# Two blocks in one kernel: the order of the opening loads, the place of the first reciprocal, and the first two feed forward tiles

**Trace summary.** One profiled execution on the slowest core, in us unless ns is written; L12 is line 12 of the kernel. 1 busy time (PEld: TensorE's weight loads), 2 busy tenths in 40 slices (PEclk: granted clock), 3 DMA queues, 4 the chain that ended last, 5 costly groups with the idle time before them and its releaser, 6 DMA issues.

```text
span 2813.5 us, 35912 instructions
## 1 busy us (share of the span) xinstructions
PE 2660.8 (95%) x12743; PEld 2118.3 (75%) x12743; DVE 1805.8 (64%) x3275; ACT 942.5 (34%) x1217; POOL 837.3 (30%) x542
## 2 busy tenths in 40 slices
PE   4999899999899899999999999999999999899997
PEld 2455345599877789999999887699877877588875
DVE  5853756699899688888888898640127533460532
ACT  2324223333377332333333222453233233322221
POOL 2100001155300144444444322244221244244442
PEclk8999999999999999999999999999999999999999
DMA  9511334333255899999999888223624432122221
GB/s 338 184 56 60 106 114 174 127 125 120 82 201 201 283 330 335 333 327 334 326 332 332 300 304 309 99 81 115 106 86 145 151 112 90 60 91 97 97 90 60
DMA packets 194826, 507.36 MB, mean 180 GB/s; under 512 B 31184, under 2 KB 83440, under 8 KB 192672
## 3 DMA queue, kind: packets, MB, share of 16 engines
q1 hardware_dynamic: 145136, 322.02, 34.1%
q0 software_dynamic: 49584, 184.04, 18.1%
HBM read 456.78 MB, written 49.22 MB: 180 GB/s over the span
## 4 chain that ended last, share of the span: by engine, by line
PE 63%; issue 16%; DVE 12%; POOL 5%; DMA 2%; ACT 1%; DVEq 1%; POOLq 0%; ACTq 0%
PE psum L1660 18%; PE psum L1962 14%; PE psum L1647 12%; PE psum L546 6%; PE psum L531 6%; POOL l_r L875 5%; DVE arena L2010 3%; DVE arena L2007 2%; DVE look_oh L2007 2%; DVE arena L2014 1%; PE psum L1387 1%; DVEq L2010 1%; PE psum L1969 1%; DVE arena L2353 1%; DVE arena L2354 1%
## 5 line engine op out<-in xcount | busy, mean ns | idle before, releaser
L900 ACT ACTIVATE arena<-psum 128x512 f32<-128x512 f32 (+8 forms) x474 | 320.3, 687 | 1118.0 <-PE psum L1647 345.4
L2007 DVE TENSOR_TENSOR arena<-arena 128x384 f32<-128x384 f32 (+8 forms) x399 | 306.1, 773 | 500.0 <-ACT arena L900 269.0
L1660 PE MATMUL psum<-e_r,e_r 128*128 128x512 f32 x2304 | 541.4, 393 | 10.5 <-DVE e_r L2007 10.5
L875 POOL TENSOR_TENSOR l_r<-arena,l_r 128x1024 fp32r<-128x1024 f32 x144 | 351.0, 2438 | 660.1 <-ACT l_r L490 660.1
L1647 PE MATMUL psum<-e_r,e_r 128*128 128x384 f32 x2048 | 532.8, 341 | 4.4 <-ACT arena L900 2.4
L1660 PEld LDWEIGHTS psum<-e_r,e_r 128*128 128x128 f32 x2304 | 434.8, 189 | 99.8 <-issue 7.7
L900 ACT ACTIVATE e_r<-arena 128x1024 fp32r<-128x1024 f32 x256 | 270.2, 1057 | 375.2 <-PE psum L1660 339.5
L1647 PEld LDWEIGHTS psum<-e_r,e_r 128*128 128x128 f32 x2048 | 364.7, 188 | 15.3 <-POOL l_r L845 6.2
L1647 PE MATMUL psum<-e_r,l_r 128*128 128x384 f32 x1024 | 343.9, 336 | 0.0
L859 POOL DMA_INDIRECT arena<-in_down_rows,arena x128 | 160.2, 1251 | 435.1 <-DMA scratch_early<-arena 198.6
L859 POOL DMA_INDIRECT arena<-in_up,arena x128 | 164.0, 1281 | 251.5 <-DVE arena L2488 123.1
(11 more groups left out here) (231 smaller groups left out, 3313.2 us busy)
## 6 DMA issues: line engine op xcount, KB each, us to landing
arena<-in_down SPq DMA_DIRECT2D x128, 512.0 KB
arena<-in_up SPq DMA_DIRECT2D x128, 512.0 KB
arena<-in_w_ada POOLq DMA_DIRECT2D x48, 512.0 KB, 6.4
scratch_gates<-arena SPq DMA_DIRECT2D x12, 2048.0 KB, 7.3
arena<-scratch_gates SPq DMA_DIRECT2D x32, 768.0 KB
arena<-in_w_in SPq DMA_DIRECT2D x44, 512.0 KB, 3.2
arena<-in_w_query SPq DMA_DIRECT2D x16, 512.0 KB, 3.2
arena<-in_w_glu SPq DMA_DIRECT2D x16, 512.0 KB, 3.2
```

The costliest lines, as they stand in the source:

```text
L875: nc.gpsimd.tensor_tensor(rr(lo, 1024, "l"), reg(RING + q % NSLOT * SLOT, 1024), rr(hi, 1024, "l").bitcast(F32), ALU.subtract).then_inc(S[ ...
L900: do(sc.activation(out, in_, f, **kw), sem)
L1660: last = mm(bank(2 * tt_ + hf), rr(w__ + tt_ * P, P), rr(x__ + hf * 512, 512), start=(first and n == 0), stop=(final and n == 2))
L2007: do(v.tensor_tensor(out, a, b, op), sem)
```

**Timings so far.**

| what | value |
|---|---|
| median of 3 runs | 2816.12 us (2812.34 to 2822.29) |
| the profiled execution | 2815.15 us, span 2813.5 us |
| TensorE matmuls busy | 2660.8 us (95%) |
| VectorE busy | 1805.8 us (64%) |
| ScalarE busy | 942.5 us (34%) |
| GpSimd busy | 837.3 us (30%) |
| DMA, mean over the span | 180 GB/s |
| one w_ada tile or in-projection weight tile | 512.0 KB |
| one tile of x | 256.0 KB |
| consts, params, w16, dtal | 695.5, 112.0, 128.0 and 16.0 KB |

**Computes.**

```python
c_act = jax.nn.silu(c)
mod = (c_act @ w_ada[l] + b_ada[l]).reshape(Bsz, N_MOD, D_MODEL)      # 6 x 1024 values
shift_m, scale_m, gate_m, shift_f, scale_f, gate_f = [mod[:, i] for i in range(N_MOD)]
h = modulate(rmsnorm(x, norm_mix[l]), shift_m, scale_m)               # x / rms * g * (1 + scale) + shift
proj = h @ w_in[l]
...
h = h + rmsnorm_2(mixed @ w_out[l], g_mix_post[l])
hn = rmsnorm_2(h, g_ffn_pre[l])
f = jnp.square(jax.nn.relu(hn @ w_ff1[l])) @ w_ff2[l]                 # 1024 -> 4096 -> 1024
h = h + rmsnorm_2(f, g_ffn_post[l])
```

**Patch.** The tile of ones is no longer a part of the constants that are loaded; VectorE sets it. Constants, parameters and the two small tensors move from GpSimd's queue to SyncE's, behind x, and w_ada tiles 8 to 15 follow them there into buffers of their own (`ADB`), so that GpSimd's refills begin with tile 16. The first four weight tiles wait for 12 and 16 modulation rows in place of 6. VectorE takes the reciprocal of the first norm after six rows, where it took it after twelve, and the square of the last norm's gain comes after row 15; its root on ScalarE comes behind the first modulation. In the feed forward the first two tiles are made together: piece k of tile 0, then piece k - 1 of tile 1.

```diff
@@ -68,7 +68,7 @@
 
 CONST = {}
 _at = 0
-for _n, _w in [("ident", P), ("causal", P), ("ones", P), ("swap", P), ("iota", P), ("iota16", 16), ("mask64", T2),
+for _n, _w in [("ident", P), ("causal", P), ("swap", P), ("iota", P), ("iota16", 16), ("mask64", T2),
                ("invcnt", POOL_G * 16), ("cidx", NB), ("cmask", NB), ("kk", SB + 1), ("sgn", 1),
                ("nsgn", 1)]:
     CONST[_n] = (_at, _w)
...
@@ -281,7 +289,7 @@
             return ap.broadcast_to(shape)
 
         ident = con("ident")
-        ones = con("ones")
+        ones = sb("all_one", [P, P])[:, :]
         causal = con("causal")
 
 
...
@@ -304,6 +312,8 @@
         HST = X
         BTOK = X + 3072
         ADA = POOLU
+        ADB = Z + 8 * T - 8 * 1024
+        assert ADB >= CONV
         CACT = YMIX
 
         HHI, HLO = R0, R0 + KT * TD
...
@@ -498,8 +508,14 @@
             if first:
                 for k in range(KT):
                     sp.dma_start(reg(X + k * T, T), io["xT"][k * P:(k + 1) * P, :]).then_inc(S[f"x_in{k}"], 16)
-                sp.wait_ge(S["mod_done"], S.base("mod_done") + 6)
+                sp.dma_start(par[:, :], io["params"]).then_inc(S["small_in"], 16)
+                sp.dma_start(cst[:, :], io["consts"]).then_inc(S["small_in"], 16)
+                sp.dma_start(w16[:, :], io["w16"]).then_inc(S["small_in"], 16)
+                sp.dma_start(dtal, io["dtal"].broadcast_to([P, 32])).then_inc(S["dtal_in"], 16)
+                for m in range(8):
+                    sp.dma_start(reg(ADB + m * 1024, 1024), io["w_ada"][8 + m]).then_inc(S[f"ada_b{m}"], 16)
                 for s in range(NSLOT):
+                    sp.wait_ge(S["mod_done"], S.base("mod_done") + (12 if s < 2 else 16))
                     sp.dma_start(reg(RING + s * SLOT, n), src[s]).then_inc(S[f"w_in{s}"], 16)
             with sp.Fori(1 if first else 0, nt * parts // NSLOT) as i:
                 for s in range(NSLOT):
...
@@ -795,11 +811,7 @@
             pool.dma_start(reg(CACT, D), io["c"].broadcast_to([P, D])).then_inc(S["c_in"], 16)
             for m in range(8):
                 pool.dma_start(reg(ADA + m * 1024, 1024), io["w_ada"][m]).then_inc(S[f"ada_in{m}"], 16)
-            pool.dma_start(cst[:, :], io["consts"]).then_inc(S["small_in"], 16)
-            pool.dma_start(par[:, :], io["params"]).then_inc(S["small_in"], 16)
-            pool.dma_start(w16[:, :], io["w16"]).then_inc(S["small_in"], 16)
-            pool.dma_start(dtal, io["dtal"].broadcast_to([P, 32])).then_inc(S["dtal_in"], 16)
-            with pool.Fori(1, 6) as i:
+            with pool.Fori(2, 6) as i:
                 for m in range(8):
 
                     alone("mod_done", i * 8 + (m - 7))
...
@@ -911,8 +923,6 @@
             act_(tick[:, 7:8], reg(CACT, 1), ACT.Sqrt, scale=0.0, bias=1.0)
             wait("ss1", 1)
             norm_root(RS[:, 0:T], bank(7), "rt1")
-            wait("g_sq", 1)
-            act_(g_sq, g_sq, ACT.Sqrt)
 
             def modulated(shift0, sem, done):
                 for k in range(KT):
...
@@ -920,6 +930,8 @@
                     h = reg(H + k * T, T)
                     act_(h, h, ACT.Identity, "~" + done, scale=gsc[:, k:k + 1], bias=mod[:, shift0 + k:shift0 + k + 1])
             modulated(0, "xr", "h_ready")
+            wait("g_sq", 1)
+            act_(g_sq, g_sq, ACT.Sqrt)
             wait("pads", 1)
 
             def conv_in(m):
...
@@ -1386,7 +1398,7 @@
             def T_(out, in_, n):
                 return nc.tensor.transpose(out, in_, cst[0:n, 0:n])
 
-            pe.wait_ge(S["small_in"], S.base("small_in") + 48)
+            pe.wait_ge(S["ones_set"], S.base("ones_set") + 1)
 
             def ssd_diag(h):
 
...
@@ -1453,6 +1465,7 @@
 
             for k in range(KT):
                 square_tok(H, 7, "sq1", k, "ss1")
+            pe.wait_ge(S["small_in"], S.base("small_in") + 48)
             in_part(pe, 0, 0, KT, lambda k: w_("h_ready", k + 1))
             for c in range(NCH):
                 for k in range(KT):
...
@@ -1978,10 +1991,32 @@
                     square_sum("sq7", t - 1, "ss7")
             square_sum("sq7", 7, "ss7")
             drained("out2")
+            def split_pair(name, ready):
+
+                def part(t, k):
+                    hi, lo = hi_lo(t)
+                    xh, xl_ = xh3(k), xl(k)
+                    for n, (w__, x_) in enumerate(((hi, xh), (hi, xl_), (lo, xh))):
+                        last = mm(bank(2 * t), rr(w__ + k * P, P, "l"), x_[:, META:T2], start=(k == 0 and n == 0),
+                                  stop=(k == 7 and n == 2))
+                    if k == 7:
+                        last.then_inc(S["unit_done"], 1)
+
+                pe.wait_ge(S["l_lo"], S.base("l_lo") + su[name] + 2)
+                pe.wait_ge(S["bank_free"], S.base("bank_free") + tiles[name] + 2)
+                for k in range(KT):
+                    ready(k)
+                    part(0, k)
+                    if k:
+                        part(1, k - 1)
+                part(1, 7)
+
             for n, half in enumerate("ab"):
                 for t in range(16):
-                    split_tile("ff1" + half, t, lambda k: (xh3(k), xl(k)),
-                               (lambda k: w_("hn_split", k + 1)) if n == 0 and t == 0 else None)
+                    if n == 0 and t == 0:
+                        split_pair("ff1a", lambda k: w_("hn_split", k + 1))
+                    elif n or t > 1:
+                        split_tile("ff1" + half, t, lambda k: (xh3(k), xl(k)))
                     if n == 0 and t == 1:
                         pe.wait_ge(S["rt7"], S.base("rt7") + 1)
                         for k in range(KT):
...
@@ -2017,6 +2052,7 @@
                 return reg(off, a * b).rearrange("p (a b) -> p a b", a=a)
 
 
+            v.memset(ones, 1.0).then_inc(S["ones_set"], 1)
             v.memset(tick[:, 0:1], 0.0).then_inc(S["bank_free"], 4)
             v.memset(tick[:, 1:2], 0.0).then_inc(S["g_mm"], GB)
             v.memset(tick[:, 2:3], 0.0).then_inc(S["g_evac"], GB)
...
@@ -2029,19 +2065,23 @@
             wait("cact", 1)
 
             def mod_row(n):
-                wait(f"ada_in{n % 8}", 16 * (n // 8 + 1))
-                do(v.tensor_tensor_reduce(out=reg(CACT + 1024, D), in0=reg(ADA + (n % 8) * 1024, D), in1=reg(CACT, D),
+                if 8 <= n < 16:
+                    wait(f"ada_b{n - 8}", 16)
+                else:
+                    wait(f"ada_in{n % 8}", 16 * max(n // 8, 1))
+                do(v.tensor_tensor_reduce(out=reg(CACT + 1024, D), in0=reg((ADB if 8 <= n < 16 else ADA) + (n % 8) * 1024, D),
+                                          in1=reg(CACT, D),
                                           scale=1.0, scalar=0.0, op0=ALU.mult, op1=ALU.add,
                                           accum_out=mod[:, n:n + 1]), "mod_done")
-            for n in range(12):
+            for n in range(6):
+                mod_row(n)
+            wait("rt1", 1)
+            do(v.reciprocal(RS[:, 0:T], RS[:, 0:T]))
+            for n in range(6, 16):
                 mod_row(n)
             wait("small_in", 48)
             tt(g_sq, pr("norm_final"), pr("norm_final"), ALU.mult)
             ts(g_sq, g_sq, EPS, None, ALU.add, sem="g_sq")
-            wait("rt1", 1)
-            do(v.reciprocal(RS[:, 0:T], RS[:, 0:T]))
-            for n in range(12, 16):
-                mod_row(n)
             b_ada = pr("b_ada")
             tt(mod[:, 0:16], mod[:, 0:16], b_ada[:, 0:16], ALU.add)
 
```

More of the change, by code:

```diff
@@ L127 @@
     "pe_5": [("acol_mm", 1), ("s5_ymm", 8)],
+    "dma_2": [("ada_b0", 16), ("down_in0", 512)],
+    "dma_3": [("ada_b1", 16), ("down_in1", 512)],
+    "dma_4": [("ada_b2", 16), ("down_in2", 512)],
+    "dma_5": [("ada_b3", 16), ("down_in3", 512)],
+    "dma_6": [("ada_b4", 16), ("up_in0", 512)],
+    "dma_7": [("ada_b5", 16), ("up_in1", 512)],
+    "dma_8": [("ada_b6", 16), ("g_in0", 256)],
+    "dma_9": [("ada_b7", 16), ("g_in1", 256)],
     "dma_1": [("g_stored0", 96), ("T_in", 1024)],
@@ L2798, in constants @@
     put("causal", n[:, None] <= n[None, :])
-    put("ones", 1.0)
     sw = np.zeros((P, P))
```

**Estimate beforehand.** TensorE was taken to wait on VectorE's chain in the opening and on its inputs in the first feed forward tile, setting the pace around both. Gains of 3.6 + 4.2 = 7.8 us led to 2808.3 us, range 2803 to 2814 us.

**Effect.** About level: a run takes 0.39% less time than it did.

| | median us | runs |
|---|---|---|
| before | 2820.45 | 9 |
| changed | 2808.96 | 9 |

The ratio of the two is 0.9961 (95% interval 0.9950 to 0.9973): 11.0 us less, 7.6 to 14.1. The profiled execution of the changed kernel took 2808.96 us, with a span of 2807.3 us.

What follows compares the result with a forecast made beforehand.

Steps and rivals of the forecast that it cites:

- a gain within 0.3%: Whole kernel: time within 0.3% of before, chance 0.51; faster by over 0.3% had 0.44, slower 0.05.
- a head start that reaches the end: After the opening: TensorE sets the pace around it, so the 3.6 us gained there should reach the end.
- the last rows at half rate: Opening: refills on the other queue make the second block's last three or four rows take about 2.6 us each.
- a start at 42.5 us: Opening: last row near 40 us, then 0.8, 0.7 and 1 us of work before TensorE starts; gain 3.6 us.
- The slower case of the forecast: Second block and first weights land after 46 us, third feed forward tile waits for its weight split: about 2826 us, chance 0.05.
- the two feed forward tiles together bring 4.2 us: Feed forward: tile 1's 24 matmuls (5.9 us) fit tile 0's idle gaps except the last two pieces (1.5 us).
- The sum: Feed forward: 5.9 us of tile 1, less 1.5 us for its last two pieces and a little for low clock: about 4.2 us.

**Why the time came out inside the forecast, and which steps of it missed.**

**Two causes, and some luck in the number.** The measured gain of the whole change is 11.0 us of 2820 (ratio 0.9961, 0.9950 to 0.9973). It comes from an opening in which VectorE's modulation rows no longer wait for their loads, so that TensorE starts 5.84 us earlier, and from two feed forward tiles made together, which shortens their stretch by 3.5 us in the profiles. With the new opening but these tiles one after the other the kernel took 4.5 us less (1.7 to 7.6); with the old opening and the tiles together 7.9 us less (5.1 to 10.7). The forecast was 2808.3 us (2803 to 2814): 2816.12 us, the median of three runs of the kernel before, less 3.6 us for the opening and 4.2 us for the tiles. Over nine runs the kernel before took 2820.45 us and the changed kernel 2808.96. So the forecast began 4.3 us too low and had a gain of 7.8 us instead of 11.0, and that the two errors nearly cancel is luck. It held a gain within 0.3% for likelier (0.51) than a larger one (0.44); it was 0.39%.

**The main cause in the opening: VectorE no longer waits for row 8.** The rows are multiplies of 1.23 us, each with one tile of w_ada, and the first in-projection matmul needs sixteen of them, 0 to 15. In the kernel before, VectorE sat idle for 7.65 us ahead of row 8, as its load was issued only at 24.15 us, once the constants had landed, and stood behind the weights. In the changed kernel tiles 8 to 15 follow the constants directly, and no row from 6 to 15 waits. The first in-projection matmul started at 46.1, 47.3 and 48.1 us in three profiles with the old opening, and at 40.3 and 41.3 us in two with the new one: 4.8 to 7.8 us. The 4.5 us that the new opening took off by itself agree with a head start that reaches the end, as forecast, though the lower end of the interval is 1.7 us. In the two profiles of before and after, 3.5 us of it are lost on the way (2364.9 us from this matmul to the feed forward's reciprocal, then 2368.3), 2.5 of them in a stretch of 309.8 us (307.3 before) that took 309.3 and 309.4 us in two more profiles with the old opening.

**It takes the parts of the opening together.** With the weights put back ahead of tiles 8 to 15 the first matmul started at 46.5 us; with the reciprocal put behind row 15 at 45.0 us; with GpSimd's refills issued at 25.01 us, in place of 29.43 us and later, at 44.5 us, against 40.3 us. With the weights ahead or the refills early, the DMA, which moves about 410 GB/s, carried something else while rows 8 to 15 were wanted; with the reciprocal put last VectorE waited 1.60 us for row 6, refills set in sooner, and the last rows came 2.57 us apart. The ones on chip are what lets the reciprocal stand early: TensorE summed the squares from 10.58 us on, where it had waited until 23.43 us for the loaded ones. That part was read from the traces and not undone by itself.

**Forecast: the last rows at half rate, a start at 42.5 us, 3.6 us gained. This step missed.** It expected GpSimd's refills to share the DMA with the last three or four of rows 8 to 15. The mechanism exists: with refills issued at 25.01 us, rows came 2.56 us apart, and the two queues moved 2.05 and 2.03 MB in 10 us. The Trainium skill, in "DMA: Bandwidth & Descriptors", section "Queues, rings and completion order", says that each DMA engine takes turns between the queues that have work, packet by packet; the trace agrees as far as the shares go, with 2.56 us a row under sharing against 1.27 us without. What failed is when it sets in. The forecast let the refills share from the ninth row on. The first was issued at 29.43 us, but from 25 to 32 us all of the DMA's 2.87 MB were of SyncE's queue, which carried rows 8 to 15 as one block, and by 32.25 us less than 0.2 of the block's 4.2 MB were still to come. So no row was late, and the start came 2.2 us earlier than forecast. Sharing fell on the weights instead, which landed at 40.2 us, just as the first input was ready. The slower case of the forecast, with weights later than 46 us and a third feed forward tile that waits for its weight split, did not come: that tile follows the sum of squares without idle time.

**Forecast: the two feed forward tiles together bring 4.2 us. The mechanism held, the size was off by some tenths either way.** Tile 1 was to run in the gaps in which tile 0 waits for its inputs. From the reciprocal ahead of these tiles to the sum of squares behind them the profile fell from 25.53 to 21.99 us, 3.5 us. The sum had only the last two pieces of tile 1 left behind the last input. In fact the last two inputs come close together (VectorE makes both in 1.63 us, where the earlier ones came 1.93 us apart), so TensorE had a backlog: 21 matmuls in 5.13 us without a gap. In two other profiles with one tile after the other (one with the new opening alone, one with early refills as well) the stretch was 26.6 and 26.7 us, with TensorE at half clock for longer in it; against those the two tiles together save 4.6 to 4.7 us. The saving reaches the end, as forecast: from the reciprocal to the end it took 402.5 to 403.5 us in four profiles with one tile after the other, and 398.6 to 398.9 us in four with both together.

**What stays open.** With the two tiles together and the old opening the kernel took 7.9 us less (5.1 to 10.7), more than the 3.5 to 4.7 us that profiles show. The clock in tile 0 was thought of as a cause: with 18 useless matmuls in its gaps the time was 0.9996 (0.9983 to 1.0008) of before. But the profile of the kernel before has the full clock there as early as that with the useless matmuls (0.99 and 0.97 of it some 11 us behind the reciprocal), so this does not test it. In the profiles half clock for longer is worth 1.1 us, which the 4.7 us already hold. So some 3 us of the timed gain of the two tiles, and at least 0.4 us by its interval, have no cause shown here. The two parts by themselves add up to 12.4 us, and both together measured 11.0 us, which their intervals allow; how the 11.0 us split between the opening and the two tiles is not settled closer than that.

**What to carry to other kernels.**

When an engine waits for loads while the DMA runs at its full rate, look at what the DMA is carrying in that wait, and put what is needed next ahead of what is needed later; prefetches from another queue count as much as those in the same one. A long instruction that waits for nothing can stand where loads are late, and may also hold back the prefetches that its engine's progress releases. Where a tile is paced by its inputs, a second tile in its gaps costs little: here 3.5 to 4.7 us were saved of the 5.9 us that its 24 matmuls take at full clock (7.41 us for 30). Useless matmuls in those gaps brought no measurable time.

**What the runs showed of the hardware that was not expected.**

A load on GpSimd's queue issued at 29.43 us moved nothing before 32 us while SyncE's queue kept the DMA busy (2.87 MB from 25 to 32 us, all of SyncE's). It is not that it waited for that queue to run empty: with the refills issued at 25.01 us the first moved nothing up to 28.75 us and then took half, with much of SyncE's work still queued. With work queued on both, each got half of some 410 GB/s.
